# Reordered loads at the start, late mask tables, and down products two and two in a two-block transformer kernel

## What was changed

The six constant loads go from SyncE's DMA queue to ScalarE's, the modulation biases first. The first raw blocks are queued behind four modulation tiles and not behind nine. The squares, the root and the scaling of the first norm come between the first tiles on VectorE. The RWKV mask tables load after the first three products have been issued and no longer at the very start. In the feed-forward stage the down products of the group before come two after the value product and two after the gate product, with the weight blocks in that order. The modulation stream's period is 5 and not 4 from the feed-forward stage on, but 3 for the six query, key and value products of the second block.

```diff
-    step("constants", loads=[(col[name], ins[f"{name}_cols"]) for name in names]
-         + [(mod_b["ada"][:, :], ins["b_ada_cols"]), (mod_b["mod"][:, :], ins["b_mod_2_cols"])],
-         ident=ins["const_ident"])
+    step("constants", loads=[(mod_b["ada"][:, :], ins["b_ada_cols"]), (mod_b["mod"][:, :], ins["b_mod_2_cols"])]
+         + [(col[name], ins[f"{name}_cols"]) for name in names], ident=ins["const_ident"])
...
-        W.add(ins["w_ffn_up"], [g, FF_G + g], k_full)
-        if g:
-            W.add(ins["w_ffn_down"], range(4), [g - 1])
+        for half in range(2):
+            W.add(ins["w_ffn_up"], [half * FF_G + g], k_full)
+            if g:
+                W.add(ins["w_ffn_down"], [2 * half, 2 * half + 1], [g - 1])
...
-    for n in range(D // NW):
-        summed = square_sums(rows, 0, n, rows_in)
-    r = inverse_rms(0, summed)
...
         for n in range(len(slots)):
             load(n)
+        W.load_ahead()
...
         for i, (part, k) in enumerate(tiles):
             qd, n = k // quarter, i % len(slots)
-            if i % (2 * quarter) == 0:
+            if i == 2:
+                for j in range(D // NW):
+                    summed = square_sums(rows, 0, j, rows_in)
+                root = inverse_rms_steps(0, summed)
+                next(root)
+            if i == 4:
+                next(root)
+                r = next(root)
+            if i % (2 * quarter) == (5 if qd == 0 else 0):
...
-    step("rw_tables", free=[], loads=[(m.masks[name], ins[f"const_{name}"]) for name in mask_names]
-         + [(m.sum_chunk, ins["const_rw_sum_chunk"])])
...
     opened(act_a, [(RW_CODES, [proj_codes[1:, :]], 0), (NW, rw_rows, 0), (NW, rw_rows, QC)])
+    step("rw_tables", free=rw_start, loads=[(m.masks[name], ins[f"const_{name}"]) for name in mask_names]
+         + [(m.sum_chunk, ins["const_rw_sum_chunk"])])
...
         need("ffn")
-        mods[1] = 4
+        mods[1] = 5
...
             product(act_a, KT, NW, up_epilogue(g, False))
+            if g:
+                down(g - 1, y, g_act, g == 1, None, (0, 1))
             product(act_a, KT, NW, up_epilogue(g, True))
...
             if g:
-                down(g - 1, y, g_act, g == 1, None)
+                down(g - 1, y, g_act, g == 1, None, (2, 3))
...
+    mods[1] = 3
     qkv_parked = [park.product(act_b, [proj2], j * NW) for j in range(6)]
+    mods[1] = 5
```

More of the change, by code:

```diff
@@ L1219, in plan_block, with down @@
     x_done = inverse_rms(2, x_summed)
-    def down(g, y, g_act, first, finish_x):
-        for n in range(D // NW):
+    def down(g, y, g_act, first, finish_x, parts=range(D // NW)):
+        for n in parts:
             def epilogue(banks, done, turn, n=n):
@@ L1686, in sync_program @@
     w = Waits(e)
-    def constants(loads, **_):
-        for dst, src in loads:
-            e.dma_start(dst, src).then_inc(s.cols_in, 16)
     def vector_rows(loads, free, **_):
@@ L1718, in end @@
         w.wait_ge(*stored)
-    work = {"constants": constants, "vector_rows": vector_rows, "ada_load": ada_load, "raw_load": raw_load,
+    work = {"vector_rows": vector_rows, "ada_load": ada_load, "raw_load": raw_load,
             "branch_load": branch_load, "out_store": out_store,
@@ L2186, in scalar_program, with constants @@
     w = Waits(e)
+    def constants(loads, **_):
+        for dst, src in loads:
+            e.dma_start(dst, src).then_inc(s.cols_in, 16)
     def vector_rows(rows, landed, **_):
@@ L2434, in pool_mix @@
         e.activation(hi, u.y_t[:, :, :], ACT.Copy).then_inc(s.pool_a, 1)
-    work = {"vector_rows": vector_rows, "split": high_part, "mod_load": mod_load,
+    work = {"constants": constants, "vector_rows": vector_rows, "split": high_part, "mod_load": mod_load,
             "rows_load": rows_load, "square_sums": square_sums, "rms_root": rms_root,
```

## The computation

```python
def first_block(x, c, ...):
    mod = silu(c) @ w_ada + b_ada              # six vectors of 2048
    sh1, sc1, g1, sh2, sc2, g2 = split(mod, 6)
    h = rms_norm(x, norm_mix) * (1 + sc1) + sh1
    x = x + g1 * hybrid_mixer(h, w_in, w_out, ...)      # RWKV-7 uses masks of 128x128
    h = rms_norm(x, norm_ffn) * (1 + sc2) + sh2
    u = causal_conv3(h @ w_ffn_up)             # 2 x 5632 columns: values and gates
    x = x + g2 * ((silu(gate(u)) * value(u)) @ w_ffn_down)
    return rms_norm(x, norm_final)

def second_block(x, c, ctx, c_ctx, ...):
    mod, mod_c = silu(c) @ w_mod + b_mod, silu(c_ctx) @ w_mod + b_mod
    # normed context -> keys, values; normed x -> queries, keys, values, pool input, gates
    x = x + ga * token_mixer(...)
    return x + gm * (relu(modulated(x) @ w_ff1) ** 2 @ w_ff2)
```

## The kernel as it stood

| | before |
|---|---|
| time, median of 3 runs | 3198.91 us |
| profiled execution, its own time | 3199.87 us |
| its span in the trace | 3198.1 us |
| TensorE busy | 2861.7 us (89%) |
| VectorE busy | 2229.7 us (70%) |
| ScalarE busy | 1344.6 us (42%) |
| mean DMA rate | 229 GB/s |
| granted TensorE clock, mean | 0.953 |

### Its profile

The page is one execution under the profiler, slowest core; times in us unless marked ns, Lnnn a source line. Parts: engine busy times, 40 slices in busy tenths (PEclk is TensorE's granted clock), DMA queues, the critical chain, the costliest instruction groups (busy, mean ns, idle before and its releaser), DMA issues. The chain is left out here.

```text
span 3198.1 us, 32831 instructions
## 1 busy us (share of the span) xinstructions
PE 2861.7 (89%) x12732; PEld 2301.1 (72%) x12732; DVE 2229.7 (70%) x2950; ACT 1344.6 (42%) x1674; POOL 131.2 (4%) x196
## 2 busy tenths in 40 slices
PE   2679989858899999999978998889998999999999
PEld 2558768746677777777766886667776888888887
DVE  5858577647679989977786667776755556555656
ACT  2333243223544444444455444554435444443443
POOL 0010111010000000000001001110000000000000
PEclk9889989879899999999999999999999999999999
DMA  8886476568577777767746886656854555555554
GB/s 322 344 304 223 152 244 210 175 224 305 190 252 245 253 254 252 249 244 269 265 161 238 327 299 226 205 185 235 317 198 147 195 186 184 186 183 191 185 185 148
DMA packets 140251, 732.21 MB, mean 229 GB/s; under 512 B 17408, under 2 KB 19264, under 8 KB 78784
## 3 DMA queue, kind: packets, MB, share of 16 engines
q1 hardware_dynamic: 73248, 505.05, 43.3%
q10 hardware_dynamic: 56416, 189.23, 17.5%
q0 software_dynamic: 10432, 35.83, 3.5%
HBM read 708.57 MB, written 21.47 MB: 228 GB/s over the span
## 5 line engine op out<-in xcount | busy, mean ns | idle before, releaser
L2459 DVE TENSOR_TENSOR w_lo<-raw,w_hi 128x1024 fp32r<-128x1024 f32 (+1 forms) x880 | 1069.5, 1222 | 620.1 <-ACT w_hi L2195 614.4
L2195 ACT ACTIVATE w_hi<-raw 128x1024 fp32r<-128x1024 f32 (+1 forms) x880 | 921.3, 1056 | 947.0 <-PE psum L1875 905.1
L1873 PE MATMUL psum<-w_hi,act_a_hi 128*128 128x512 f32 (+1 forms) x2016 | 836.7, 415 | 106.2 <-DVE w_lo L2459 50.2
L1874 PE MATMUL psum<-w_lo,act_a_hi 128*128 128x512 f32 (+1 forms) x2016 | 814.8, 404 | 0.0
L1875 PE MATMUL psum<-w_hi,act_a_lo 128*128 128x512 f32 (+1 forms) x2016 | 813.0, 403 | 0.0
L1873 PEld LDWEIGHTS psum<-w_hi,act_a_hi 128*128 128x128 f32 x2016 | 392.8, 195 | 202.8 <-issue 58.8
L1875 PEld LDWEIGHTS psum<-w_hi,act_a_lo 128*128 128x128 f32 x2016 | 392.2, 195 | 92.6
L1874 PEld LDWEIGHTS psum<-w_lo,act_a_hi 128*128 128x128 f32 x2016 | 393.3, 195 | 84.3
L1873 PE MATMUL psum<-w_hi,act_b_hi 128*128 128x512 f32 x640 | 265.0, 414 | 5.8 <-DVE w_lo L2459 5.8
L1874 PE MATMUL psum<-w_lo,act_b_hi 128*128 128x512 f32 x640 | 257.1, 402 | 0.0
L1875 PE MATMUL psum<-w_hi,act_b_lo 128*128 128x512 f32 x640 | 256.8, 401 | 0.0
(11 more groups left out here) (437 smaller groups left out, 2739.8 us busy)
## 6 DMA issues: line engine op xcount, KB each, us to landing
raw<-w_ff SPq DMA_DIRECT2D x128, 1024.0 KB, 4.8
mod_raw<-w_mod ACTq DMA_DIRECT2D x192, 512.0 KB, 5.5
raw<-w_ffn_up SPq DMA_DIRECT2D x88, 1024.0 KB, 6.7
raw<-w_in SPq DMA_DIRECT2D x80, 1024.0 KB, 6.4
mod_raw<-w_ada ACTq DMA_DIRECT2D x128, 512.0 KB, 5.0
raw<-w_ffn_down SPq DMA_DIRECT2D x44, 1024.0 KB, 6.7
raw<-w_in_moba SPq DMA_DIRECT2D x24, 1024.0 KB, 6.0
x_res<-w_ada SPq DMA_DIRECT2D x16, 1024.0 KB, 7.1
```

The lines of the kernel that those rows point to most:

```text
L1873: e.matmul(out, act.hi[:, k0 + k, rows], hi[:, k, :], start=first and k == 0, stop=False)
L1874: e.matmul(out, act.hi[:, k0 + k, rows], lo[:, k, :], start=False, stop=False)
L2195: e.activation(hi, src, ACT.Copy).then_inc(s.w_hi, 1)
L2459: return e.tensor_tensor(out, a, b, op)
```

## Timing with the edit

Faster: a run takes 0.87% less time than it did.

The kernel after takes 3168.68 us (median of 4 runs, 3164.67 to 3176.71) beside 3198.35 us before (median of 4 runs, one more than in the table above). The ratio is 0.9913 with a 95% interval of 0.9890 to 0.9937, so 28 us faster (20 to 35); the medians alone lie 29.7 us apart. The prediction was 3179 us with a range of 3158 to 3195. The profiled execution took 3176.71 us (span 3174.8 us), the slowest of the four, so the traces show 23 us of difference and not 28.

What follows compares the result with a forecast made beforehand. The prediction took two places to matter, the opening (set by VectorE) and the first feed-forward stage (TensorE waiting for VectorE's down additions). Its terms, -10 - 15 + 2 + 3 = -20 us, gave 3179 us, range 3158 to 3195.

Steps and rivals of the forecast that it cites:

- the feed-forward stage gains 15 us and gives 2 back: First feed-forward stage: 13 us from the longer modulation period, a little from pairing, 15 us together; 2 us lost at the context norm.
- "a little": Feed-forward stage: the paired down products add a little to the longer period's 13 us, making 15 us.
- a lighter VectorE lets TensorE issue more: Feed-forward stage: TensorE issues 673 instead of 654 matmuls per 160 us; reaching that over some 450 us gives 13 us.
- the context norm loses 2 us of cover: Feed-forward stage: two products fewer hide the context norm, 2 us lost.
- the opening gains 10 us: Kernel start: modulation tiles come some 3 us earlier, raw blocks land before their splits; first product near 50 us, 10 us earlier.
- the later quarters keep their length: Quarters after the opening: they do not shrink, with VectorE busy 53.80 of 60 us and DMA at 369 GB/s.
- the late mask tables cost 3 us: RWKV loads: the tables load on GpSimd's queue among them, ten issues of about 0.54 us, 3 us lost.
- modulation moved behind the stage costs 0: Behind the feed-forward stage: the modulation moved there meets a VectorE with room, 0 us.

## Afterwards

### Why the prediction was right on the whole, and where it was not

The main cause of the measured gain is that VectorE, nearly full in the feed-forward stage, holds up TensorE less there, above all behind the rows of four short down products: TensorE's waits for banks that the down additions release fell from 27.3 to 6.4 us, and the time that its lowered clock withheld (the share of the clock not granted, summed over the stage) from 28.7 to 23.0 us. With the down products paired and the modulation stretched, and nothing else changed, the kernel took 3174.05 us against 3198.98 us, 24 of the 28 us. The stage itself went from 862.4 to 847.5 us, and to 846.0 us in the whole change. That VectorE's work is the cause and not DMA traffic was shown by two runs: one of two modulation vectors left out shortened the stage by 10.1 us, half of the tiles' bytes left out did not shorten it (864.2 us).

- Forecast: the feed-forward stage gains 15 us and gives 2 back. It gained 16.4 us net in the trace. The size was right; its division was not. The prediction put 13 us on the longer modulation period and "a little" on the pairing. Alone, the period shortened the stage by 11.5 us and the pairing by 9.8 us, and together by 14.9 us: they win partly the same time. The step that failed is the one that read the pairing's worth as a small remainder. VectorE's busy time is hardly changed by pairing (706.5 against 707.8 us); what changes is that it no longer falls behind in a row of short products.
- Forecast: a lighter VectorE lets TensorE issue more. The prediction read this from two windows of the kernel before, of 1200 to 1360 and 1360 to 1520 us, with 654 and 673 matmuls; after the change they hold 650 and 654, so the gain did not come as this rate, and that the stage's total came near the forecast is in part luck. The row of four down products cost twice: TensorE waited up to 3.5 us for a bank, and its granted clock then fell. Its two levels are 2.4 and 1.2 GHz; behind a wait of 3.49 us the matmuls followed one another every 0.43 us, and 5.7 us later every 0.23 us. Of the eight rows with such waits, each of the six in mid-stage had such a slow stretch (two of them with a further wait in the row), and one of the two behind. With the down products in pairs, one was left of nine 20 us windows in mid-stage with a lowered clock (dips), and the withheld clock fell from 28.7 to 20.0 us while idle time fell by only 2.6 us. The Trainium skill, "TensorE: Matmul & The Clock Gate", section "HAM oscillation — how this bites in real kernels", says that waits between bursts of matmuls can drop the clock again and again, each at a cost in the work behind the wait; this trace agrees, with a low stretch behind seven of the eight rows.
- Forecast: the context norm loses 2 us of cover. TensorE's waits for it rose from 9.5 to 12.3 us: right.
- Forecast: the opening gains 10 us, with the first product near 50 us. It came at 54.2 us, and alone the opening was worth 4 us (0 to 8). This is the term that was mis-sized. The prediction counted the raw blocks ahead of tiles 4 to 7 but overlooked that the same blocks share the DMA engines with x, which is on ScalarE's queue behind the constants. x took 22.9 us from issue to landing, where it took 8.7 us before; the squares could not start before 27.12 us, and VectorE stood 10.77 us for them. Whether the raw blocks or the four tiles queued ahead of them delayed x more, no run separated. The 10.31 us wait for raw blocks was exchanged for this one. The tiles were issued 3.6 us earlier (at 1.67 and not at 5.25 us), but the first was not worked off as soon as it had landed: it waited until 17.75 us for the last small constant, which was moved to ScalarE's queue, issued at 3.55 us and 14.2 us under way. That two tiles come before the norm and that the raw blocks land before their splits was right. The Trainium skill, "DMA: Bandwidth & Descriptors", section "Issuing engines are not separate DMA queues", says that transfers started by different engines run on the same 16 DMA engines and interleave, and that another issuer saves only the time of issue; the trace agrees, with the 14.2 and 22.9 us.
- Forecast: the later quarters keep their length. Right: some 29 us a quarter, and the 6.3 us won at the first product were still 6.3 us at the last features of the first norm.
- Forecast: the late mask tables cost 3 us. They cost nothing that shows: they were issued from 162 to 167 us and landed in some 7.5 us, and the first product with a mask ran at 233.8 us. Beside the trace of before it was 6.2 us early, all that the opening had won. The issues were counted as a loss without looking when the tables are first needed.
- Forecast: modulation moved behind the stage costs 0. It paid: with the periods alone the part from the feed-forward stage to the last norm shortened by 5.5 us, most of it in the context products, where the longer period holds too: TensorE's waits for VectorE between the stage and the second block's own tokens fell from 12.8 to 8.3 us. Then 3 us were lost in the last stage (745.2 against 742.3 us), where modulation work now runs beside the last norm.

In sum, the forecast of 20 us becomes the 23 us of the two traces so: 4.8 us less from the opening (5.2 us are left at the feed-forward norm), 3.4 us more from the stage, 1.6 us more from the work behind it (4.6 us won, 3.0 us lost), 3 us not lost at the tables. Misses on both sides cancel, so the closeness of the sum is in part luck too. The other 5 us up to the measured 28 us lie in the scatter of executions: the profiled one was the slowest of its kernel, and between traces of kernels with the same code there, the part from the first norm's last features to the feed-forward norm took 655.4 us in one and 661.3 us in another.

The largest waits that are left in the stage were not foreseen. Three times ScalarE stands for the reload of the vectors that the modulation matrices are multiplied with, for 8.2, 10.5 and 11.8 us after the change, and TensorE behind it for 2.9, 7.0 and 5.8 us (7.0, 2.2 and 2.3 us before). With the longer period alone one such wait of 9.8 us is among the bank waits, which is why these stay at 30.4 us; of the eight rows of four the clock fell behind three only, with waits of 3.5, 9.8 and 3.4 us. With pairing and period together, three of the four dips stand behind these reloads.

What stays open is what earlier reloads would give, and whether the longer period helps by VectorE's smaller load or by where its steps fall among the short products; no run separated these.

### What to carry to other kernels

Short products whose epilogues add on VectorE should not follow one another in a row: put long products between them, even though VectorE's busy time does not change by it, and judge the result by granted clock as well as by idle time. Where a stage's second engine is nearly full (here VectorE, 147 of 160 us), move work that can wait to stages with room, and measure both moves apart, since they may win the same time. Then list the longest waits that are left: here three reloads of 1 MB now hold up TensorE for 15.7 us. Before data is queued earlier, list everything else that shares the DMA engines at that moment, and check which of it is the new last one.

### What the runs showed of the hardware that was not expected

With three raw blocks and four tiles queued at once, the DMA engines were fully busy from 10 to 30 us at 419 to 424 GB/s, and an 8 KB transfer on another issuer's queue took 14.2 us from issue to landing (8.3 us before, when it was issued on SyncE's queue ahead of the tiles). From 34 to 36 us they then stood idle, because VectorE, waiting for the squares, freed no slot.
